# Sample path placed inside the second sequence's channel mixer, with deeper x rings and rearranged seams

## What was changed

- The sample path loses its own phase and its own weight slots. Its items are put into the channel phase of the second sequence: rotary and queries in group 1's `gu`, scores of a token every few items from there on, values from the second half of group 2's `gu`, and its gates, branches, `wo`, `gu` and `dn` in group 3, each right behind the prompt's use of the same weight slot. Keys and values are loaded apart; queries go through DRAM and are broadcast to 128 partitions by DMA. Its tiles lie over buffers that are free at that time.
- The first mixer phase reads x through 6 buffers instead of 4 and normalised rows through 4 instead of 2; keys and queries of the first two projections are interleaved by tile, and the values come behind them.
- In every channel group the transposes of the normalised rows go alternately to ScalarE and VectorE; the gates' tanh is issued behind them; the first `wo` tile is split, so that it waits for the last column of the mixed rows only in its last matmul; a square root on one element is issued ahead of the norms.
- In the last group the second half of `dn` runs tile by tile, with that tile's final norm behind it.

Cut; also changed are the consumers of the new items, the other sample functions (the same arithmetic as before, on other tiles), and the removal of the old sample phase.

```diff
+            first = []
+            for t in range(4):
+                for k in range(2):
+                    first += [lambda t=t, k=k, kind=kind: self.rope_tile(0, k, kind, t, 0) for kind in "KQ"]
+            values = [lambda i=i: self.v_piece(0, 0, i) for i in range(8)]
+            first += values[0:2]
             tiles = [self.token_norm("x0", i, 0, NS if i == 16 else 128) for i in range(17)]
-            for i in range(4):
+            for i in range(6):
                 self.add("xload", **tiles[i])
-            self.add("trig", s=s, t=0)
+                if i == 3:
+                    self.add("trig", s=s, t=0)
             def take(i):
                 self.add("norm", **tiles[i])
+                if i + 6 < 17:
+                    self.add("xload", **tiles[i + 6])
+                    if (i + 6) % 4 == 3:
+                        self.add("trig", s=s, t=(i + 6) // 4)
+            for i in range(4):
+                take(i)
+            for i in range(17):
...
+                self.add("turn", 0.6, bank=i % 3, by=("act", "dve")[i % 2], **tiles[i])
                 if i + 4 < 17:
-                    self.add("xload", **tiles[i + 4])
-                    if (i + 4) % 4 == 3:
-                        self.add("trig", s=s, t=(i + 4) // 4)
-            def turn(i):
-                self.add("turn", 0.6, bank=i % 3, by=("act", "dve")[i % 2], **tiles[i])
-            take(0)
-            take(1)
-            for i in range(16):
-                turn(i)
-                if i + 2 < 17:
-                    take(i + 2)
-                if i % 4 == 3:
-                    for _ in range(2):
-                        first.pop(0)()
-            turn(16)
+                    take(i + 4)
+                if i >= 3:
+                    first.pop(0)()
...
+            self.group(self.steps(s, 0), values[2:], 5)
...
+    def gate(self, s, g, oc, at_once=True):
         n = self.slot(s, g, "g%d" % (oc // 2))
-        for ab in range(2):
-            self.add("gate", 1.73, G=4 * s + g, s=s, g=g, oc=oc, ab=ab, n=n, bank=self.ring8())
-    def turn2(self, it):
-        self.add("turn", 0.6, bank=self.ring8(), by="act", **it)
+        its = [dict(G=4 * s + g, s=s, g=g, oc=oc, ab=ab, n=n, bank=self.ring8()) for ab in range(2)]
+        for it in its:
+            self.add("gate", 1.73, **it)
+            if at_once:
+                self.add("tanh", **it)
+        return its
+    def turn2(self, it, by="act"):
+        self.add("turn", 0.6, bank=self.ring8(), by=by, **it)
     def phase_b(self, s):
         self.add("chan", s=s)
         for g in range(4):
             G = 4 * s + g
+            last = (s, g) == (1, 3)
             for j in range(4):
                 if g == 0:
                     self.add("xt", G=G, s=s, g=g, j=j)
             for oc in range(8):
                 if g == 0 or oc >= 2:
                     self.gate(s, g, oc)
+                    if last and oc % 2:
+                        self.add("s_gate", 1.8, i=oc // 2, n=self.number[s, g, "g%d" % (oc // 2)], bank=self.ring8())
                 n = self.slot(s, g, "pa%d" % (oc // 4))
                 self.add("pa", 1.73, G=G, s=s, g=g, oc=oc, n=n, bank=self.ring8())
                 self.add("pb", 0.43, G=G, s=s, g=g, oc=oc, bank=self.ring8())
+                if last and oc % 4 == 3:
+                    self.add("s_pa", 1.8, i=oc // 4, n=n, bank=self.ring8())
+                    self.add("s_pb", 0.45, i=oc // 4, bank=self.ring8())
                 if oc == 0 and g:
                     self.final_norm(s, g - 1)
                 if oc == 3 and g:
                     for j in range(4):
                         self.add("xt", G=G, s=s, g=g, j=j)
+                if (s, g) == (1, 2):
+                    self.sample_scores((9, None, 10, None, 11, None, None, None)[oc])
+            if (s, g) == (1, 1):
+                self.add("s_load")
             n2 = []
+            self.add("root", s=s)
             for j in range(4):
-                for n in range(2):
-                    m = self.slot(s, g, "wo%d" % n)
-                    self.add("wo", 1.73, G=G, s=s, g=g, j=j, n=n, m=m, bank=self.ring8())
+                its = [dict(G=G, s=s, g=g, j=j, n=n, m=self.slot(s, g, "wo%d" % n), bank=self.ring8())
+                       for n in range(2)]
+                for part in ((1, 2) if j == 0 else (0,)):
+                    for it in its:
+                        self.add("wo", (1.73, 1.5, 0.22)[part], part=part, **it)
                 n2.append(self.token_norm("xt", j, s))
                 n2[-1]["G"] = G
                 self.add("norm", **n2[-1])
                 if j >= 2:
-                    self.turn2(n2[j - 2])
+                    self.turn2(n2[j - 2], ("act", "dve")[j % 2])
+                if last and j == 1:
+                    self.add("s_mT", 0.6, bank=self.ring8())
+            if last:
+                for n in range(2):
+                    self.add("s_wo", 1.8, i=n, n=self.number[s, g, "wo%d" % n], bank=self.ring8())
+                self.nid += 1
+                self.add("s_norm", nid=self.nid - 1)
+            later = []
             for j in (2, 3):
                 if g < 3:
-                    self.gate(s, g + 1, j - 2)
-                self.turn2(n2[j])
+                    later += self.gate(s, g + 1, j - 2, False)
+                self.turn2(n2[j], ("act", "dve")[j % 2])
+            for it in later:
+                self.add("tanh", **it)
+            if (s, g) == (1, 2):
+                self.add("s_gate", 1.8, i=0, n=self.number[1, 3, "g0"], bank=self.ring8())
             tiles = [self.token_norm("x1", 4 * g + i, 1) for i in range(4)] if s == 0 else []
             for fc in range(22):
                 if tiles and fc in (0, 2):
@@ -458,19 +494,103 @@
                     self.turn2(tiles[(fc - 8) // 3])
                 n = self.slot(s, g, "gu%d" % (fc // 2))
                 self.add("gu", 3.46, G=G, s=s, g=g, fc=fc, n=n, bank=self.ring8(), bank2=self.ring8())
+                if s == 1:
+                    self.sample_step(g, fc)
+            if last:
+                self.add("s_aT", 1.5, bank=self.ring8())
             banks = [self.ring8() for _ in range(8)]
-            for n in range(2):
+            def dn(n, part, j):
+                m = self.slot(s, g, "dn%d" % (3 * n + part))
+                self.add("dn", 1.5, G=G, s=s, g=g, n=n, part=part, j=j, m=m, bank=banks[4 * n + j])
+            def sample_dn(n, part, bank):
+                m = self.slot(s, g, "dn%d" % (3 * n + part))
+                self.add("s_dn", (1.8, 1.8, 1.4)[part], n=n, part=part, m=m, bank=bank)
+            for n in range(1 if last else 2):
                 for part in range(3):
-                    m = self.slot(s, g, "dn%d" % (3 * n + part))
-                    if (s, g, n, part) == (0, 3, 0, 1):
-                        for t in range(4):
-                            self.add("trig", s=1, t=t)
                     for j in range(4):
-                        self.add("dn", 1.5, G=G, s=s, g=g, n=n, part=part, j=j, m=m, bank=banks[4 * n + j])
-        self.final_norm(s, 3)
-    def final_norm(self, s, g):
-        for j in range(4):
+                        dn(n, part, j)
+                        if (s, g, n, part, j) == (0, 3, 0, 0, 3):
+                            for t in range(4):
+                                self.add("trig", s=1, t=t)
+                        if (s, g) == (1, 1) and j == 3:
+                            self.sample_scores(3 + 3 * n + part)
+                        if (s, g) == (1, 2) and (j == 3 or (n, part, j) == (1, 1, 1)):
+                            self.sample_values(banks[4 - 4 * n + self.sv % 4])
+                    if last:
+                        sample_dn(n, part, banks[7])
+            if last:
+                for part in range(3):
+                    sample_dn(1, part, banks[0])
+                for j in range(4):
+                    for part in range(3):
+                        dn(1, part, j)
+                    self.final_norm(s, 3, (j,))
+                    if j == 0:
+                        self.nid += 1
+                        self.add("s_final", nid=self.nid - 1)
+        if s == 0:
+            self.final_norm(s, 3)
...
+    def sample_load(self, b):
+        if b < NS:
+            self.add("s_loadk", b=b)
+    def sample_scores(self, b):
+        if b is not None:
+            self.add("s_scores", b=b)
+            if b:
+                self.sample_load(b + 1)
+    def sample_values(self, bank):
+        b = self.sv
+        if b == NS:
+            self.add("s_new", 1.2, bank=bank)
+        elif b < NS:
+            self.add("s_values", 1.2, b=b, bank=bank)
+            if b + 2 < NS:
+                self.add("s_loadv", b=b + 2)
+                self.add("s_cast", b=b + 2)
+        self.sv += 1
+    def sample_step(self, g, fc):
+        if g == 1:
+            if fc < 5:
+                self.add("s_rope", i=fc)
+            if fc == 5:
+                self.add("s_query")
```

(220 more changed lines are left out.)

630 lines of the change are left out of this document (275 added, 355 removed).

## The computation

```python
D_MODEL = 1024; SEQ = 2048; D_FF = 2816; HEAD_DIM = 64; DIL = (1, 4, 16)
def layer(x, pos):                      # prompt: causal; sample: one token against its caches
    h = _rmsnorm(x, norm1_g)
    z = h @ w_in                        # q, k, v of mixer A, of mixer B in 3 groups, two gates
    oa = attention(rope(qa), rope(ka), va, sinks)          # window 128, 16 heads over 2 kv heads
    ob = merge([attention(rope(q), rope(k), v) for 3 groups])   # dilations 1, 4, 16; 4 heads each
    m = sigmoid(gate_a) * (oa @ w_pa) + sigmoid(gate_b) * (ob @ w_pb)
    x = x + m @ w_o
    gu = _rmsnorm(x, norm2_g) @ w_gu
    x = x + (silu(gu[..., :D_FF]) * gu[..., D_FF:]) @ w_down
    return _rmsnorm(x, final_norm_g)
# the caches, shifted by one row, with the new k and v as last row, are outputs too
```

## The kernel as it stood

| | |
|---|---|
| measured, 3 runs | 2762.66 us median (2762.43 to 2764.86) |
| profiled execution | 2762.64 us; its span on the slowest core 2761.1 us |
| cores' spans | 2742.6 to 2761.1 us |
| busy share | PE 86%, VectorE 38%, ScalarE 39%, GpSimd 16% |
| chain that ended last | PE 71%, VectorE 9%, ScalarE 7%, issue 6%, DMA 4% |
| granted TensorE clock, last five of 40 slices | 8, 5, 5, 5, 8 tenths |

### Its profile

The page is one execution under the profiler, slowest core; times in us unless marked ns, Lnnn a source line. Parts: engine busy times, 40 slices in busy tenths (PEclk is TensorE's granted clock), DMA queues, the critical chain, the costliest instruction groups (busy, mean ns, idle before and its releaser), DMA issues.

```text
span 2761.1 us, 39019 instructions; the slowest of 8 cores (2742.6 to 2761.1 us)
## 1 busy us (share of the span) xinstructions
PE 2361.1 (86%) x12816; PEld 1207.9 (44%) x12816; DVE 1040.8 (38%) x1512; ACT 1081.5 (39%) x1944; POOL 433.5 (16%) x333
## 2 busy tenths in 40 slices
PE   3896888889999999898999888899899998973445
PEld 1564445444444444343656454444444443432232
DVE  4454755222331422223466653212213214125441
ACT  4553499633241341242554799311312303112111
POOL 2452422000100100003553221101001001000000
PEclk8998999999999999999999999999999999985558
DMA  6896933255755655657656922446556555454326
GB/s 181 110 119 120 131 60 88 93 190 188 238 199 183 220 199 191 216 193 194 154 146 179 157 77 92 191 168 206 183 179 225 168 182 218 160 177 137 114 66 237
DMA packets 85009, 450.70 MB, mean 163 GB/s; under 512 B 10370, under 2 KB 29650, under 8 KB 54898
## 3 DMA queue, kind: packets, MB, share of 16 engines
q1 hardware_dynamic: 76034, 390.36, 43.6%
q0 software_dynamic: 8784, 57.86, 12.7%
HBM read 460.61 MB, written 144.74 MB: 219 GB/s over the span
## 4 chain that ended last, share of the span: by engine, by line
PE 71%; DVE 9%; ACT 7%; issue 6%; DMA 4%; POOL 1%; DVEq 0%; POOLq 0%; SPq 0%; ACTq 0%
PE pbank L937 23%; PE pbank L951 11%; PE pbank L748 9%; PE pbank L889 7%; PE pbank L901 4%; PE pbank L775 3%; ACT arena L1089 2%; DMA pb<-arena 2%; PE pbank L815 2%; DVE arena L1521 1%; ACT arena L1184 1%; PE pbank L924 1%; DVE arena L1426 1%; DVE arena L1407 1%; PE pbank L971 1%
## 5 line engine op out<-in xcount | busy, mean ns | idle before, releaser
L937 PE MATMUL pbank<-arena 128*128 128x512 bf16 x2816 | 629.0, 386 | 26.3 <-ACT arena L1117 26.3
L937 PEld LDWEIGHTS pbank<-arena 128*128 128x128 bf16 x2816 | 278.4, 99 | 367.5 <-issue 51.0
L748 PE MATMUL pbank<-arena 128*128 128x512 bf16 x1344 | 331.1, 392 | 30.6 <-DVE arena L1337 14.0
L1433 DVE TENSOR_TENSOR arena<-pbank,arena 128x512 bf16<-128x512 f32 x176 | 121.8, 692 | 511.7 <-PE pbank L937 478.2
L951 PE MATMUL pbank<-arena 128*128 128x512 bf16 x1408 | 305.2, 379 | 0.0
L1089 ACT ACTIVATE arena<-arena 128x1024 bf16<-128x1024 f32 (+1 forms) x99 | 104.0, 1050 | 456.1 <-DVE arena L1442 287.8
L1200 ACT ACTIVATE arena<-pbank 128x512 f32<-128x512 f32 x176 | 105.1, 597 | 426.8 <-PE pbank L937 426.6
L1724 POOL TENSOR_TENSOR arena<-arena 128x512 bf16<-128x512 f32 x64 | 80.7, 1264 | 1174.0 <-DVE arena L1417 1174.0
L1159 ACT ACTIVATE arena<-pbank 128x512 bf16<-128x512 f32 (+1 forms) x400 | 235.6, 592 | 29.9 <-PE pbank L825 24.3
L889 PE MATMUL pbank<-arena 128*128 128x512 bf16 x1024 | 231.5, 379 | 0.0
L748 PEld LDWEIGHTS pbank<-arena 128*128 128x128 bf16 x1344 | 133.5, 101 | 180.6 <-issue 59.1
(11 more groups left out here) (147 smaller groups left out, 3040.2 us busy)
## 6 DMA issues: line engine op xcount, KB each, us to landing
arena<-wb_b SPq DMA_DIRECT2D x207, 1024.0 KB, 6.2
arena<-xp SPq DMA_DIRECT2D x64, 512.0 KB, 7.7
sb<-cb SPq DMA_DIRECT2D x32, 1022.0 KB, 9.2
wb_b<-wb POOLq DMA_DIRECT2D x23, 1024.0 KB, 17.8
yp<-arena POOLq DMA_DIRECT2D x32, 512.0 KB, 3.7
arena<-wb_b SPq DMA_DIRECT2D x18, 768.0 KB, 5.7
arena<-cb SPq DMA_DIRECT2D x48, 256.0 KB, 2.9
arena<-wa POOLq DMA_DIRECT2D x10, 1024.0 KB, 13.7
```

The costliest lines, as they stand in the source:

```text
L748: mm = pe.matmul(PB(it["bank"]), w[:, c8, it["c0"]:it["c0"] + 128], hT[:, c8, t * 512:(t + 1) * 512], start=(c8 == 0), stop=(c8 == 7))
L937: mm = pe.matmul(PB(bank), w[:, c8, c0 + (fc % 2) * 128:c0 + (fc % 2 + 1) * 128], h2T[:, c8, :], start=(c8 == 0), stop=(c8 == 7))
L1433: dve.tensor_tensor(aT[:, fc, :], PB(it["bank2"]), sgt[fc % 2], op=ALU.mult).then_inc(*E.hit("act", (G, fc)))
```

## Forecast, written ahead of the run

TensorE was taken to bound the second channel phase, busy 645 of 690 us; 2763 - 284 + 71 + 15 - 24 - 8 - 4 = 2529 us, forecast 2525 us, 8 times in 10 between 2492 and 2565 us.

## On the chip

Run time went down by 9.9%.

The changed kernel takes 2490.3 us; its ratio to the kernel before is 0.9007, with a 95% interval of 0.8985 to 0.9029, which is 273 us less.

A forecast was written before the change was run, and what follows sets the result against it.

The forecast's parts named there:

- the sample path no longer runs by itself: Behind the prompt's last matmul: removing the sample phase, with TensorE half idle at clock 0.50, saves 284 us.
- three norms that no longer stand behind the last matmul: At the kernel's end: one tile's norms instead of four behind the last matmul, -4 us.
- what the seams of the channel groups give back: In the channel groups: half of TensorE's 26.3 us and 20.9 us waits comes back, -24 us.
- my expectation that the wait at the output projection, alone, brings a clock stretch in most groups: Output-projection seam alone put back: 8 waits of 2.6 us, 21 us, plus 5 to 13 us of half-clock stretches.
- The sample path inside the second channel phase: Second channel phase: the sample adds 71 us of TensorE work and 15 us of stalls.
- 15 us of stalls: Second channel phase: stalls of banks and of loads behind the sample's scores and copies, +15 us.
- the values: Sample path: 17 steps of 14 narrow matmuls at 1.2 us a step, 20 us.
- token pieces: Sample path: 25 token pieces of 8 matmuls each, 67 us at mixed clock, about 48 us at full clock.
- The start: First 69 us, TensorE busy 25.7 us: deeper rings give perhaps -8 us.
- The rival: In-order ScalarE, VectorE and SyncE queues block on cache loads, stalling prompt matmuls: about 2770 us; slower given 0.03.

## Review

### Why the time fell by more than was predicted

**The main cause of the outcome: the sample path no longer runs by itself.** Behind the prompt's last matmul the kernel before took 299.2 us, in which TensorE was busy 137.0 us at a mean granted clock of 0.61; now 11.8 us stand there. With the waits inside the channel groups put back as they were, and the sample path left where the change put it, the kernel still took 2540.6 us, 220 us less than the kernel before by its ratio. The prediction had 284 us for this and 4 us for three norms that no longer stand behind the last matmul, 288 us together; measured are 287.4 us. This step was right. The move gives most of the 273 us: 287.4 us at the end, less what the sample path costs in its new place.

**The step that missed: what the seams of the channel groups give back.** A seam is a place in each group of 512 tokens where TensorE waits: ahead of the output projection for the last column of the mixed rows, and ahead of the first gate-and-up piece for the copies of the transposed rows. The prediction took the 20.9 us and 26.3 us that TensorE was shown waiting there, let half come back, 24 us, without a reason for the half, and put nothing on the matmuls behind a wait. With the seams alone put back as they were, the kernel took 2540.6 us instead of 2490.3, so they are worth 50 us; on core 0 they are 27.9 us in the first channel phase and 26.5 us in the second. Two things were missing. First, about three quarters of the idle time came back and not half, 34.8 us of 47.2: in the first channel phase TensorE's idle time fell by 17.0 us, in the second by 17.8 us (48.2 us with the old seams, 30.4 us with the new). The waits themselves fell from 20.9 to 0.6 us and from 26.3 to 11.1 us. Second, busy time came back as well, 10.8 us and 8.8 us on the same matmuls (721.26 to 710.52 us in the first, 770.61 to 761.86 us in the second), because matmuls behind a wait had run at the lower of the clock's two levels, 1.2 GHz. That this is the clock, and follows from the idle TensorE, is shown by a run with the old seams in which overwritten matmuls filled the waits: it was 19 us faster than with the old seams alone, with 18 matmuls more in every group, and at the seam looked at 6.8 us at a granted clock of 0.50 were gone, the clock there being 1.00.

The Trainium skill, "TensorE: Matmul & The Clock Gate", in its section "Terms", prices time at a throttled clock as that time times the share of clock lost, so half of it at 1.2 GHz. The trace agrees within a tenth: in the first channel phase of core 0 the clock's record holds 37.4 us at 0.50 with the old seams and 13.6 us with the new; half of the difference is 11.9 us, and 10.8 us of busy time went. In the second channel phase it is further off: 37.5 us and 23.9 us, half of the difference 6.8 us, and 8.8 us of busy time went.

**Which edit does it.** With only the first output-projection tile put back whole, the kernel took 2507.5 us (+17). On core 0 its waits of 2.6 us a group came back, 14.1 us of idle time over both channel phases, and with them 2.7 us of busy time; the clock fell at this wait in two of the seven groups that have it. With only the copies, the tanh and the square root put back, it took 2519.8 us (+29): a wait of 3.9 us instead of 1.1 us in most groups, 17.5 us of idle time and 15.7 us of busy time on core 0. So my expectation that the wait at the output projection, alone, brings a clock stretch in most groups was wrong. With both seams old the clock fell at it in five of these seven groups, and its 512 matmuls took 121.5 us on core 0, against 116.3 us with this seam alone put back and 113.5 us in the changed kernel: the two seams together cost more than one by one, and why was not tried.

In the fourth group of the first sequence core 0 gained nothing (185.0 us with the old seams, 185.3 us with the new, 3.9 us of it a late weight load), and core 2 neither; on the six other cores this group went from 185 us to 179.4 to 181.2 us. On core 0 a stretch of 10.2 us at 0.50 is left there in the changed kernel, where TensorE waits twice for normalised rows (2.4 and 3.8 us). This group, unlike the others, has no gates of a next group between its transposes; that this is the reason was not tried.

The changed kernel in the second group of the first sequence, core 0, first what TensorE waited for (us, times, longest), then the stretch (length, busy time of TensorE, its weight loads, VectorE, ScalarE and GpSimd, granted clock, DMA share, GB/s): 1.1 us of waits, a clock of 1.00, and 9.0 us less than the 186.5 us of before.

```profile
PE pbank L1069 <- DVE arena L1495: 1.1, 1, 1.1
```

```profile
698.70:876.20 177.50, 176.45 (x866) 81.82 (x864) 55.05 (x80) 59.96 (x94) 12.27 (x12) 1.00 0.67 216
```

**The sample path inside the second channel phase** was put at 71 us of TensorE work and 15 us of stalls. With the old seams on both sides it cost 74.5 us, 58.3 busy and 16.2 idle. In the mean of the eight cores it is 70.9 us. The idle time was well sized. The work was put 13 us too high, mostly for the values, estimated at 20 us from 50 us of the kernel before (2550 to 2600) at half clock, in which 175 matmuls took 24.3 us. Of these, 25 were wide ones that the changed kernel no longer has, and they took 9.3 us:

```profile
L998 PE MATMUL pbank<-arena 16*128 16x512 bf16 x10 | 5.1, 606 | 0.0
L998 PE MATMUL pbank<-arena 16*128 16x256 bf16 x15 | 4.2, 416 | 0.0
```

The other 150 took about 100 ns each at 0.50, so an estimate from these rows is 50 ns at full clock, 11 us for the 224 value matmuls. From the lines of the changed kernel's third group of the second sequence and then of its fourth, core 0:

```profile
L1029 PE MATMUL pbank<-arena 128*128 128x512 bf16 x64 | 18.4, 440 | 12.2 <-DVE arena L1575 12.2
...
L1145 PE MATMUL pbank<-arena 128*128 128x1 bf16 x192 | 7.0, 163 | 0.0
...
L1140 PE MATMUL pbank<-arena 128*128 128x8 bf16 x32 | 3.1, 168 | 3.8 <-ACT arena L1376 3.8
```

```profile
L1097 PE MATMUL pbank<-arena 128*16 128x512 bf16 x144 | 33.7, 379 | 0.0
...
L1029 PE MATMUL pbank<-arena 128*128 128x512 bf16 x64 | 15.1, 379 | 0.8 <-DVE arena L1693 0.8
...
L1109 PE MATMUL pbank<-arena 128*16 128x512 bf16 x44 | 10.0, 379 | 0.0
```

The narrow value matmuls took 10.1 us (7.0 + 3.1), 45 ns each. The 188 wide matmuls of the last group's token pieces took 43.7 us (33.7 + 10.0), near the 48 us forecast for 200 of them at full clock; all 200 took 46.8 us. Where the sample stalls the prompt is the third group's branches: TensorE waited 12.2 us there for the gated product on VectorE (L1575), whose queue also held scores of three sample tokens, and the same 64 matmuls took 18.4 us there, not the 15.1 us of the fourth group. That the scores make this wait was read from the order of VectorE's queue; they were not moved in a run.

**The start** was put at -8 us and gave -4.8 us on core 0. TensorE's waits for the normalised rows fell from 37.4 us to 28.4 us, but one of them is now 27.0 us long, where the longest had been 15.4 us: the first tile comes later. The waits for the copies of the transposes rose from 14.0 to 18.4 us, so the two kinds together fell by 4.6 us in the first 100 us. In the first 30 us an x tile landed 19.0 us after its request in the median, where it had been 8.8 us; whether the larger number of loads at the start is the cause was not tried. Over the eight cores this phase runs from 499.7 to 514.2 us in the changed kernel, so the 4.8 us are smaller than the spread. The second mixer phase is 3.5 us shorter on core 0, and the spread over the cores (439.2 to 444.9 us) is larger than this; no cause is claimed.

**The sum.** Most misses went the same way: about 30 us more from the seams (54.4 us on core 0 instead of 24; 11 us of that is idle time and 20 us busy time), 12 us less for the sample path and 3.5 us in the second mixer phase, against 3 us less at the start and 0.6 us less at the end. The terms of the prediction added up to 234 us; with these differences they give the 276 us of core 0. The rival, in which queues blocked by cache loads return the time to 2770 us, did not happen. With the old seams the second sequence's second group, with the sample's rotary, new keys and nine tokens' scores in it, took 186.3 us, as in the kernel before. Its third group grew by 28.5 us (184.4 to 212.9) and its fourth by 46.0 us (181.6 to 227.6).

### What to carry to other kernels

Price a seam of TensorE by two differences, idle time and busy time on the same count of matmuls: where the granted clock reads 0.50 behind a wait, half of that stretch belongs to the wait's price (here 19.6 us beside 34.8 us of idle time). Take the cost of narrow matmuls from rows that hold them alone, and halve it where those rows are at half clock and the change runs them at full clock (here 50 ns estimated, 45 ns measured; with wide ones left among them the estimate was twice too high). A serial tail moved beside a busy phase costs its work there plus the stalls where its chain shares an engine's queue with the prompt's (74.5 us on core 0 here, for 287 us).

### What the runs showed of the hardware that was not expected

Adding 18 matmuls of 128x512 to a group's waits shortened the group from 186.5 to 183.5 us. With the output projection's seam alone put back, its wait of 2.6 us left the clock at 1.00 in five of the seven groups of core 0 that have it. With the transposes' seam alone put back, whose wait is 3.9 us, a group of the same matmuls ran 6.8 us at 0.50. With both put back the clock fell at the 2.6 us wait in five of the seven.
